# One inference step of a hybrid trunk on eight cores: the weights' cast moved, a norm's squares summed on another engine, the inverse deviation placed in PSUM

## What was changed

The change has four parts.

1. The float32 weights past the first ten tiles are cast by DMAs from device memory to device memory (wts to wbf), issued by GpSimd, with ten in flight at most; every use of such a tile, that of chunk (0, 0) too, is then a load from wbf. The first ten tiles still come through the ring and are kept from there.
2. ScalarE writes the squares of blocks 0 to 6 in float32; GpSimd adds them up one after the other in six additions, and the last one rounds the sum to bfloat16. TensorE meets the ones with two blocks (the sum, and the squares of block 7) in place of eight.
3. The reciprocal root (rstd) of the prompt columns is written into the PSUM bank of the squares; VectorE multiplies from there, and the bank comes free after the last multiplication. The SBUF buffer lvar comes free at the exponential.
4. The scheduler's model has new durations and the new jobs, so the orders on all engines and the banks change.

```diff
-CAST_US, LOAD_US, CAST_LAT, LOAD_LAT = 3.4, 1.5, 5.0, 2.2
-FIRST_US = [2.0] + [14.0 + 3.4 * i for i in range(RING - 1)]
+CAST_LAT, LOAD_US, LOAD_LAT = 9.0, (3.0, 1.5), 2.2
+FIRST_US = [10.0] + [24.0 + 4.9 * i for i in range(RING - 1)]
 MOVES = {"stc": 3.0, "xa": 6.0, "xb": 6.6, "la": 1.5}
+CAST_FROM, CAST_EVERY = 45.0, 5.5
...
-    own = [(("D", "z", g, k, c, hd, KC - 1), HOP), (("A", "sq", g, k, c, hd, KC - 1), HOP - 2.2)]
+    own = [(("D", "z", g, k, c, hd, KC - 1), HOP), (("A", "sq", g, k, c, hd, KC - 1), HOP - 1.08), (("G", "sa", g, k, c, KC - 2), HOP - 0.86)]
+    for oc in range(1, KC - 1):
+        d.job("G", ("sa", g, k, c, oc), G_US, [(("A", "sq", g, k, c, hd, oc), HOP)])
...
-    d.job("P", ("ln", g, k, c, int(s)), 2.98 if s else 2.58, own, line=c, rank=0, banks=((("lnp", g, k, c), 0.0), (("lnq", g, k, c), 0.86)))
+    d.job("P", ("ln", g, k, c, int(s)), 1.70 if s else 1.30, own, line=c, rank=0, banks=((("lnp", g, k, c), 0.0), (("lnq", g, k, c), 0.86)))
...
+def cast_at(t):
+    return 0.0 if t < RING else CAST_FROM + CAST_EVERY * (t - RING)
...
+    for t in range(RING, NIT):
+        d.at(d.job("G", ("cast", t), 0.55, rank=0), cast_at(t))
...
-            order["G" if use[0:2] == (0, 0) else "S"].append((freed[it - RING], ("feed", it)))
-        if use[0:2] == (0, 0):
-            order["S"].append((min(first_use[it], came[it] + 0.5) if it >= RING else first_use[it], ("keep", it)))
+            order["S"].append((freed[it - RING], ("feed", it)))
+        else:
+            order["S"].append((came[it], ("keep", it)))
...
+        sq32 = [xb[c][:].rearrange("p k n -> p (k n)").bitcast(F32).rearrange("p (k n) -> p k n", k=KC // 2) for c in range(2)]
...
-                    q = bank(("lnq", g, k, c), (LNV, (g, k, c)))
-                    for kc in range(KC):
-                        w.wait_ge(SQ, (g, k, c, kc))
-                        i = mm(q[:, :], ones[:], xb[c][:, kc, :], kc == 0, kc == KC - 1)
-                    i.then_inc(*LNQ.tick((g, k, c)))
+                    q = bank(("lnq", g, k, c), (AP, (g, k, c, KC - 1)))
+                    w.wait_ge(SQA, (g, k, c, KC - 2))
+                    mm(q[:, :], ones[:], xb[c][:, KC - 2, :], True, False)
+                    w.wait_ge(SQ, (g, k, c, KC - 1))
+                    mm(q[:, :], ones[:], xb[c][:, KC - 1, :], False, True).then_inc(*LNQ.tick((g, k, c)))
...
+                    if oc > 2 and oc < KC - 1:
+                        w.wait_ge(SQA, (g, k, c, oc - 2))
+                    dst = xb[c][:, oc, :] if oc == KC - 1 else sq32[c][:, (oc + 1) % 2 + 1 if oc else 0, :]
                     if k == 0:
-                        act(xb[c][:, oc, :], xa[c][:, oc, :], AF.Square).then_inc(*SQ.tick((g, k, c, oc)))
+                        act(dst, xa[c][:, oc, :], AF.Square).then_inc(*SQ.tick((g, k, c, oc)))
                     else:
-                        act(xb[c][:, oc, :], xa[c][:, oc, :], AF.Square, bias=PD(48 + (k - 1) * 8 + oc)).then_inc(*SQ.tick((g, k, c, oc)))
+                        act(dst, xa[c][:, oc, :], AF.Square, bias=PD(48 + (k - 1) * 8 + oc)).then_inc(*SQ.tick((g, k, c, oc)))
...
-                    if ln_prev:
-                        w.wait_ge(AP, ln_prev[-1] + (KC - 1,))
-                        if s and k > 0:
-                            w.wait_ge(APS, 0 if k == 1 else k - 1)
-                    ln_prev.append((g, k, c))
+                    if rstd_prev:
+                        w.wait_ge(LNE, rstd_prev[-1])
+                    if s and k > 0:
+                        w.wait_ge(APS, 0 if k == 1 else k - 1)
...
-                    act(lvar[:, 0:wid], lvar[:, 0:wid], AF.Exp, scale=-0.5).then_inc(*LNE.tick((g, k, c)))
+                    act(ps(("lnq", g, k, c))[:, :], lvar[:, 0:CN], AF.Exp, scale=-0.5).then_inc(*LNE.tick((g, k, c)))
+                    if s:
+                        act(lvar[:, CN:wid], lvar[:, CN:wid], AF.Exp, scale=-0.5).then_inc(*LNE.tick(("S", k)))
+                    rstd_prev.append(("S", k) if s else (g, k, c))
...
-                        tt(xa[c][:, kc, :], xa[c][:, kc, :], lvar[:, 0:CN], MUL).then_inc(*AP.tick((g, k, c, kc)))
+                        tt(xa[c][:, kc, :], xa[c][:, kc, :], ps(("lnq", g, k, c))[:, :], MUL).then_inc(*AP.tick((g, k, c, kc)))
...
-                elif kind == "feed":
-                    load_w(a[0])
+                elif kind == "cast":
+                    t, = a
+                    used = ITEMS[t][2]
+                    w.wait_ge(WL[t % RING], t - RING)
+                    e.dma_start(out=wbf_d[t, :, 0:used], in_=wts_d[t, :, 0:used]).then_inc(*WL[t % RING].tick(t))
+                elif kind == "sa":
+                    g, k, c, oc = a
+                    w.wait_ge(SQ, (g, k, c, oc))
+                    if oc > 1:
+                        w.wait_ge(SQA, (g, k, c, oc - 1))
+                    dst = xb[c][:, oc, :] if oc == KC - 2 else sq32[c][:, 0, :]
+                    tt(dst, sq32[c][:, 0, :], sq32[c][:, (oc + 1) % 2 + 1, :], ADD).then_inc(*SQA.tick((g, k, c, oc)))
...
-                    used = ITEMS[USES[it][2]][2]
+                    used = ITEMS[it][2]
                     if it == 0:
                         w.wait_ge(XAL[1][3], (0, 3))
-                    w.wait_ge(WL[it % RING], it)
-                    e.dma_start(out=wbf_d[USES[it][2], :, 0:used], in_=ring[it % RING][:, 0:used]).then_inc(*WS[it % RING].tick(it))
+                    w.wait_ge(WL[it], it)
+                    e.dma_start(out=wbf_d[it, :, 0:used], in_=ring[it][:, 0:used]).then_inc(*WS[it % RING].tick(it))
                 elif kind == "feed":
                     it, = a
                     t = USES[it][2]
                     used = ITEMS[t][2]
                     free_place(w, it)
-                    w.wait_ge(WS[FIRST[t] % RING], FIRST[t])
+                    if t < RING:
+                        w.wait_ge(WS[t], t)
+                    else:
+                        w.wait_ge(WL[t % RING], t)
```

More of the change, by code:

```diff
@@ L412, in plan_norm @@
     hd = HEADS - 1 if k == RET else 0
-    own = [(("D", "z", g, k, c, hd, KC - 1), HOP), (("A", "sq", g, k, c, hd, KC - 1), HOP - 2.2)]
+    own = [(("D", "z", g, k, c, hd, KC - 1), HOP), (("A", "sq", g, k, c, hd, KC - 1), HOP - 1.08), (("G", "sa", g, k, c, KC - 2), HOP - 0.86)]
+    for oc in range(1, KC - 1):
+        d.job("G", ("sa", g, k, c, oc), G_US, [(("A", "sq", g, k, c, hd, oc), HOP)])
+        if oc < KC - 3:
+            d.wanted.append((("G", "sa", g, k, c, oc), HOP, d.jobs[("A", "sq", g, k, c, hd, oc + 2)]))
     if s:
@@ L416, in plan_norm @@
         own += [(("D",) + last, HOP), (("A",) + last, HOP - 2.0)]
-    d.job("P", ("ln", g, k, c, int(s)), 2.98 if s else 2.58, own, line=c, rank=0, banks=((("lnp", g, k, c), 0.0), (("lnq", g, k, c), 0.86)))
+    d.job("P", ("ln", g, k, c, int(s)), 1.70 if s else 1.30, own, line=c, rank=0, banks=((("lnp", g, k, c), 0.0), (("lnq", g, k, c), 0.86)))
     sq_us = 0.24 if s else 0.0
-    d.job("A", ("ln", g, k, c, int(s)), A_US + (0.25 if s else 0.0), [(("P", "ln", g, k, c, int(s)), HOP - 1.72 - sq_us)], rank=0, table=LN_T)
-    v = d.job("D", ("lv", g, k, c, int(s)), D_US + (0.25 if s else 0.0), [(("P", "ln", g, k, c, int(s)), HOP), (("A", "ln", g, k, c, int(s)), HOP)], rank=0)
+    d.job("A", ("ln", g, k, c, int(s)), A_US + (0.25 if s else 0.0), [(("P", "ln", g, k, c, int(s)), HOP - 0.44 - sq_us)], rank=0, table=LN_T)
+    d.job("D", ("lv", g, k, c, int(s)), D_US + (0.25 if s else 0.0), [(("P", "ln", g, k, c, int(s)), HOP), (("A", "ln", g, k, c, int(s)), HOP)], rank=0)
     d.job("A", ("lr", g, k, c, int(s)), 1.35, [(("D", "lv", g, k, c, int(s)), HOP)], rank=0, table=LN_T)
@@ L423, in plan_norm @@
         u = d.job("D", ("ls", g, k, c, q), 1.25, [(("A", "ln", g, k, c, int(s)), HOP)])
-        d.job("D", ("la", g, k, c, q), 1.35, [(("D", "ls", g, k, c, q), 0.1), (("A", "lr", g, k, c, int(s)), HOP)])
+        v = d.job("D", ("la", g, k, c, q), 1.35, [(("D", "ls", g, k, c, q), 0.1), (("A", "lr", g, k, c, int(s)), HOP)])
         d.job("A", ("la", g, k, c, q), 1.45, [(("D", "la", g, k, c, q), HOP - 0.6)])
@@ L785, in held_by @@
         kind = j.unit[0]
-        return "fp" if kind in ("rq", "rk") else "rS" if kind in ("rqS", "rkS") else "lvar" if kind in ("ln", "la") else None
+        return "fp" if kind in ("rq", "rk") else "rS" if kind in ("rqS", "rkS") else "lvar" if kind in ("ln", "lr") else None
     def tile_time(j):
@@ L797, in tile_time, with moved @@
             return math.inf
[L798 to L803, removed]
-        q, t = queue, 0.0
[L806 to L810, removed]
+        return moved(len(uses), [(j.first_tile + i) % NIT for i in range(n)])[1]
+    def moved(first, tiles):
+        q, t = queue, 0.0
+        for i, tl in enumerate(tiles):
+            it = first + i
+            if it < RING:
+                t = FIRST_US[it]
+                continue
+            q = max(q, cast_at(tl) + CAST_LAT, freed[it - RING] + 0.4)
+            q += LOAD_US[q > cast_at(NIT - 1)]
```

(33 more changed lines are left out.)

## The computation

```python
def layer_norm(x, g, b):
    xf = x.astype(jnp.float32)
    mu = jnp.mean(xf, -1, keepdims=True)
    var = jnp.mean(jnp.square(xf - mu), -1, keepdims=True)
    return ((xf - mu) * lax.rsqrt(var + LN_EPS) * g + b).astype(x.dtype)

def swiglu(x, w_in, w_out):
    g, u = jnp.split(x @ w_in, 2, axis=-1)
    return (jax.nn.silu(g) * u) @ w_out
...
for layer in range(DEPTH):
    x = layer_norm(ALPHA * x + 0.5 * swiglu(x, ffn1_w_in[layer], ffn1_w_out[layer]), ...)
    # m is the retention mixer in layer 0, the RG-LRU mixer in layer 1
    x = layer_norm(ALPHA * x + m, ...)
    x = layer_norm(ALPHA * x + 0.5 * swiglu(x, ffn2_w_in[layer], ffn2_w_out[layer]), ...)
```

## Where the time went without the edit

| | |
|---|---|
| time before, median of 3 runs | 2976.82 us (2972.37 to 3087.77) |
| the profiled execution's own time | 2973.96 us |
| its span, slowest core (core 0) | 2972.3 us |
| spans of the eight cores | 2946.8 to 2972.3 us |
| TensorE busy | 2859.0 us, 96% |
| VectorE, ScalarE, GpSimd busy | 48%, 38%, 13% |
| DMA moved | 555.72 MB, 187 GB/s in the mean |

### Its profile

How to read it: one execution, slowest core, us unless ns; L and a number is a source line. 1 busy time by engine, 2 the same in 40 slices (tenths; PEclk the granted TensorE clock), 3 DMA queues, 4 the chain that set the end, 5 groups by cost and what they waited for, 6 DMA issues and landing times.

```text
span 2972.3 us, 47596 instructions; the slowest of 8 cores (2946.8 to 2972.3 us)
## 1 busy us (share of the span) xinstructions
PE 2859.0 (96%) x16106; PEld 1363.9 (46%) x16416; DVE 1428.9 (48%) x2382; ACT 1136.9 (38%) x1705; POOL 388.4 (13%) x514
## 2 busy tenths in 40 slices
PE   7999999999999998999999999999999999999997
PEld 3444444444444443444444444444444444444453
DVE  1224667452323476564334656655431245766733
ACT  2113344341312555643223444543331136456422
POOL 1001310110010140320000110010000002324300
PEclk9999999999999999999999999999999999999999
DMA  9678895599999998998878766653444434444441
GB/s 216 164 174 171 196 242 155 139 201 234 241 237 241 196 216 181 223 261 252 261 245 274 223 199 213 214 173 131 142 137 148 142 128 130 151 128 134 139 164 61
DMA packets 179481, 555.72 MB, mean 187 GB/s; under 512 B 19632, under 2 KB 22576, under 8 KB 178992
## 3 DMA queue, kind: packets, MB, share of 16 engines
q1 hardware_dynamic: 115472, 387.88, 39.2%
q0 software_dynamic: 28960, 97.66, 22.4%
q10 hardware_dynamic: 34816, 67.12, 7.1%
HBM read 510.04 MB, written 140.20 MB: 219 GB/s over the span
## 4 chain that ended last, share of the span: by engine, by line
PE 85%; DVE 5%; issue 4%; DMA 3%; ACT 1%; POOL 1%; DVEq 0%; SPq 0%; ACTq 0%; POOLq 0%
PE ps L1172 84%; DVE s_reg L2083 1%; DMA s_xb<-xT 1%; DMA s_wb<-wts 1%; DVE s_xa L1803 1%; PE ps L1175 1%; DVE s_xa L1800 1%; DVE s_reg L1800 1%; DVE s_reg L1803 1%; DMA s_xa<-xT 1%; DMA wbf<-s_wb 0%; DMA s_regC<-sret 0%; POOL s_reg L2147 0%; DVE s_fp L1800 0%; PE ps L1171 0%
## 5 line engine op out<-in xcount | busy, mean ns | idle before, releaser
L1172 PE MATMUL ps<-s_xb,s_wb 128*128 128x512 bf16 x7141 | 1623.6, 382 | 61.2 <-DMA s_wb<-wts 15.5
L1172 PEld LDWEIGHTS ps<-s_xb,s_wb 128*128 128x128 bf16 x7296 | 707.7, 98 | 905.7 <-issue 91.4
L1172 PE MATMUL ps<-s_reg,s_wb 128*128 128x512 bf16 x3763 | 857.5, 381 | 14.9 <-DVE s_reg L1800 6.9
L1800 DVE TENSOR_TENSOR s_reg<-ps,s_reg 128x512 bf16<-128x512 f32 x352 | 241.2, 690 | 880.5 <-PE ps L1172 749.7
L1552 ACT ACTIVATE s_reg<-ps 128x512 bf16<-128x512 f32 x520 | 306.7, 597 | 896.9 <-PE ps L1172 892.4
L1172 PEld LDWEIGHTS ps<-s_reg,s_wb 128*128 128x128 bf16 x3856 | 373.8, 98 | 454.8 <-issue 23.2
L1803 DVE SCALAR_TENSOR_TENSOR s_xa<-s_xa,s_pder,ps 128x512 f32<-128x512 f32 x320 | 225.4, 743 | 169.8 <-PE ps L1172 167.5
L1552 ACT ACTIVATE s_xb<-s_xa,s_pder 128x512 bf16<-128x512 f32 x160 | 115.2, 721 | 421.5 <-DVE s_xa L1803 383.6
L2154 POOL DMA_DIRECT2D s_wb<-wts x184 | 99.3, 541 | 1010.9 <-PE ps L1172 752.4
L1552 ACT ACT_TABLE_LOAD x146 | 187.3, 1283 | 71.2 <-PE ps L1172 57.2
L2147 POOL TENSOR_TENSOR s_reg<-s_fp 128x512 bf16<-128x512 f32 x64 | 80.5, 1278 | 467.6 <-DVE s_fp L1800 467.4
(11 more groups left out here) (112 smaller groups left out, 1573.5 us busy)
## 6 DMA issues: line engine op xcount, KB each, us to landing
s_wb<-wbf SPq DMA_DIRECT2D x498, 512.0 KB, 4.3
wbf<-s_wb SPq DMA_DIRECT2D x177, 512.0 KB, 10.2
s_wb<-wts POOLq DMA_DIRECT2D x176, 512.0 KB, 10.1
s_regC<-sret ACTq DMA_DIRECT2D x64, 512.0 KB, 6.1
ret_s<-s_regC ACTq DMA_DIRECT2D x64, 512.0 KB, 7.2
s_xa<-xT SPq DMA_DIRECT2D x16, 512.0 KB, 10.9
yT<-s_xa SPq DMA_DIRECT2D x16, 512.0 KB, 8.9
s_wb<-wbf SPq DMA_DIRECT2D x12, 416.0 KB, 3.4
```

The source lines that it names most:

```text
L1172: return e.matmul(out, lhs, rhs, start=start, stop=stop)
L1800: return e.tensor_tensor(out=out, in0=x, in1=y, op=op)
```

## Forecast, written ahead of the run

TensorE, busy 2859.0 of 2972.3 us, was taken to set the time: 2976.8 - 31 (matmuls) + 5 (GpSimd queue, PSUM bank) - 4 (idle won back) = 2947 us, 2915 to 2980 in 8 of 10 cases.

## On the chip

Change in run time: +13.3%.

The changed kernel takes 3374.2 us (median of 4 runs, 3361.51 to 3599.82) against 2977.24 us before: a ratio of 1.1326, 95% interval 1.1309 to 1.1343. It is slower by 13%, and the forecast was 1% faster. All eight cores are longer (3317.8 to 3374.1 us).

A forecast was written before the change was run, and what follows sets the result against it.

The forecast's parts named there:

- a cast and two loads, about the same: DMA engines, per tile: a cast (3.6 us) and two loads cost about what a cast, store and load cost.
- the share of 0.98: DMA engines between 750 and 1100 us: already 0.98 busy before the change; that stretch was expected to stay full.
- The rival that I named: Full DMA engines delay casts, additions and loads: 50 us and more against 31, ending near 3000; slower by over 2%: 0.04.
- casts that hold up the additions: GpSimd's queue: late casts delay a norm's last addition; 5 us allowed for this and the longer hold of a PSUM bank.
- every 5.5 us: Cast DMAs: they would run every 5.5 us instead of at the pace of use.
- The start stays as it is: TensorE's start: 16 us idle in the first 25 was to remain, since it waits for the same first loads.
- The stretch behind 1100 us is relieved: DMA share 0.90 there was to ease; of TensorE's 24 us idle from 1100 to 1500, 4 us were taken off.
- 144 matmuls, 31 us: TensorE in 24 norms: each loses 6 of 8 matmuls by the ones, 0.216 us each, 31.1 us saved.
- GpSimd's additions: GpSimd in the norms: 144 additions of about 1.28 us, 184 us on an engine busy for 388 us.
- TensorE would not wait much for a norm's sum: End of a norm's chain: blocks come some 4.7 us apart, so only the last addition is near the end.

The follow-up runs named there:

- paced casts: The changed kernel, with the cast of tile t held until TensorE has used tile t-20, and the model ordering casts by the same rule: 3251.64 us, ratio 1.0932.
- the norm's part alone: The kernel before with float32 squares, six GpSimd additions, two blocks meeting the ones and rstd in PSUM; casts still through the ring: 2988.99 us, ratio 1.0051.

## Looking back

### Why the prediction was wrong

**The main cause.** The kernel lost 397 us because the casts from device memory to device memory, together with the loads that every first use now needs, ask more of the DMA path than there is while the casts run, so that TensorE waits for weights. Leaving out every second cast in a version with paced casts took the time from 3251.6 to 2999.4 us, with all loads and matmuls kept. In the changed kernel TensorE's waits in the first 1350 us grew from 55 to 375 us, 225.1 of them directly for loads from the bfloat16 copy; most of the rest hung on other loads that came late on the same path, the parameter table (58.1 us) and a retention state (34.8 us).

**The step that failed: "a cast and two loads, about the same" as a cast, a store and a load.** The forecast gave the cast 3.6 us of the sixteen DMA engines, took a second load to cost what the store had cost, and so put nothing into its sum for the DMA path. From 600 to 1000 us the trace before gives 3.56 + 2 x 1.55 = 6.7 us for a tile, the one after 4.35 + 2 x 1.77 = 7.9 us. The kernel before used a new tile every 1368 / 185 = 7.4 us; so 6.7 fitted and 7.9 didn't. The forecast had the share of 0.98 in its rows and took it for a queue that is full but keeps up. With so little to spare, a rise of 1.2 us per tile turns the spare time into a wait.

**What this sum doesn't reach.** An excess of 7.9 - 7.4 = 0.5 us for each of 185 tiles is 93 us (an estimate from these rows), and with paced casts the kernel still took 263 us more than with the norm's part alone (3251.6 against 2989.0). With padded rows a cast and two loads took 3.96 + 2 x 2.13 = 8.2 us, more than in the changed kernel, and yet the time was 71 us shorter. So the sum tells on which side of the pace of use the need lies, not how long the kernel gets. In the paced kernel 56 us are lost from 75 to 150 us alone (TensorE busy for 18.9 us, before for 74.5); where the rest goes is open.

**What the sum left out: bytes at the device memory.** In the old scheme the store of a cast tile read SBUF; in the new one its place is taken by a load, and the cast itself writes to memory. Per tile of the first chunk the memory moves 1.05 + 0.52 + 0.52 = 2.10 MB before (float32 read, copy written, one load) and 2.62 MB after (one more load). The pages agree:

```profile
HBM read 510.04 MB, written 140.20 MB: 219 GB/s over the span
```

before, and after:

```profile
HBM read 600.35 MB, written 140.20 MB: 219 GB/s over the span
```

From 600 to 1000 us the kernel before drew 2 x 33.09 + 57.42 = 123.6 MB from and into memory, 309 GB/s for each core; the changed kernel 3 x 26.22 + 35.86 + 5.95 = 120.5 MB, 301 GB/s; with padded rows it was 318 GB/s, and with paced casts 319 GB/s between 1000 and 1300 us. Four mixes of DMAs end within 6% of each other while the engines are 89 to 99% busy. At 315 GB/s, 2.62 MB take 8.3 us, over the 7.4 us of use; for 185 tiles that is an excess of some 170 us (an estimate from these rates). So the memory's rate may be the ceiling as well as the engines; that isn't shown, for no run tells the two apart, since none moved bytes without touching memory. The Trainium skill (HBM Reference, Specifications (TRN2)) gives an effective 358 GB/s per core when both cores of a pair stream; reads and writes counted together, the highest rate here is 319 GB/s, 11% under that, so the runs agree with it as an upper bound.

**The rival that I named was the right one, priced far too low.** I said that full DMA engines could make casts and loads late and end near 3000 us, and gave slower by over 2% a chance of 0.04. The direct waits for loads were 243.3 us over the whole span. In my price the waits sat at 12 norms, 4 us each, by way of GpSimd's additions; in fact the weights themselves came late, wherever TensorE stood.

**Casts and additions in one queue: it worked the other way round.** The forecast feared casts that hold up the additions. In the changed kernel the additions held up the casts: the order on GpSimd was fixed before, and when TensorE fell behind at the start, GpSimd stood for 149.95 us in front of a norm's addition (its timeline behind 127.10 us, where it had issued a cast):

```profile
277.54 1.25 POOL L2164 TENSOR_TENSOR s_xb<-s_xb 128x512 f32<-128x512 f32 x1 [149.95 <-ACT s_xb L1563]
278.75 1.49 POOL L2197 DMA_DIRECT2D wbf<-wts  x3
```

So no cast went out for 151 us, with the DMA share at 0.53 from 150 to 300 us, and behind that they came in bunches, over all 8.0 us apart in the mean (175 from 28.1 to 1422.7 us) and not 5.5. What this is worth wasn't measured. It isn't needed for the loss: with the norm as before, and no additions, TensorE still waited 464.1 us for loads from the copy.

**What made it worse, each measured alone on the changed kernel.** The casts were ordered ahead of use, every 5.5 us: holding them to the pace of use gives 122 us (3374.2 to 3251.6). Ten in flight: with two it is 87 us less (3287.2, one execution). Packets: rows that touch let a cast go out in 32 packets of 16 KB; padding the rows brings back packets of 4 KB, and 71 us (3303.6). These overlap and can't be added. My reading, which no run shows by itself, is that they are about who is served first on a path that is full: the casts take turns with the loads that TensorE stands waiting for. The Trainium skill (DMA: Bandwidth & Descriptors, Queues, rings and completion order) says that an engine goes round its queues packet by packet; the traces agree with that only in part. At the start 96 KB of parameters took 105.2 us to land beside ten casts with large packets, 29.9 us with small ones, and 15.7 us in the kernel before; but two casts in flight with large packets gave 28.8 us as well, and between 600 and 1000 us a load from the bfloat16 copy took 28.1 us beside large packets and 30.4 us beside small ones. In the changed kernel the late parameters alone are a wait of 58.1 us of TensorE.

**"The start stays as it is": true of the first 25 us, and wrong right behind.** TensorE was busy for 8.75 of the first 25 us (8.66 before) and for 54.5 of the first 75 (55.4). From 75 to 150 us it was busy for 10.4 us, before for 74.5 us: it waited 25.6 and 16.0 us for its first two loads from the bfloat16 copy, then for the parameters, with up to ten casts in flight beside them.

**"The stretch behind 1100 us is relieved": wrong.** The sum took 4 us off for that. The casts were still going out until 1423 us, and from 1100 to 1500 us TensorE idled 70 us, before 24.

**The clock.** Where TensorE waits often, its granted clock falls: 0.87 in the mean over the first 1350 us, 0.59 from 75 to 150 us, where it was busy for 10.4 of 75 us, against 0.99 and 1.00 before; from 2000 to 3000 us it is 0.99 to 1.00 again. All waits grew from 77.6 to 451 us, 373 us; less 31 us of matmuls that leaves about 60 of the 402 us between the two spans. I put these down to matmuls that run at the lower level of the clock; no run varied the clock by itself.

**144 matmuls, 31 us: gone, but not gained.** With the norm's part alone 16272 weight loads remain of 16416, and the kernel takes 2989.0 us against 2972.3 us, 1.0051 (1.0035 to 1.0068). The waits rose by 33 us (77.6 to 111.0) and the mean clock of the profiled core fell from 0.989 to 0.985. The forecast allowed 5 us for casts that hold GpSimd's queue and for the PSUM bank. GpSimd's program has casts that wait for a free place among its arithmetic; the one long wait that was followed back, 10.3 us of TensorE, went back to a cast in front of the recurrence's products. Whether the new orders or the additions as such brought the rest wasn't tried.

**What held.** The count and the price of the matmuls, GpSimd's additions (144, 1333 ns each against an estimate of 1.28 us), and that TensorE would not wait much for a norm's sum: with that part alone it waited 2.4 us at most for it.

### What to carry to other kernels

A DMA share of 0.98 says that nothing is left, even where the engines wait for nothing: before anything is added there, count the bytes at the device memory and the engines' time for each tile, and hold them against the time in which a tile is used (here 6.7 before and 7.9 us after, against 7.4 us). That says whether the path will hold, not how much time is lost when it doesn't. A store out of SBUF that is replaced by a load from memory isn't the same traffic. Work that runs ahead on a full path delays what is needed now (pacing it gave 122 us here, smaller packets 71). And a DMA that waits for something, in the queue of an engine whose arithmetic others wait for, can hold these up (here 10.3 us of TensorE in one place).

### What the runs showed of the hardware

- Between 600 and 1000 us a cast from device memory to device memory took 4.35 us of the sixteen engines for 0.52 MB written (all queues together at a share of 0.89), the same cast into SBUF 3.56 us (share 0.99).
- A cast between contiguous tiles in memory goes out in 32 packets of 16 KB written (26.22 MB in 1600 packets); 64 unused elements behind each row bring it to about 4 KB, and the DMA time of a cast is then 400 x 0.552 / 55.8 = 3.96 us, that of a load 400 x 0.356 / 67.0 = 2.13 us.
- Reads and writes at the device memory counted together, a core moved 301 to 319 GB/s in four kernels with all eight cores running and the DMA engines 89 to 99% busy.
